# x also in channel-major form, rstd applied after the products, x/B/C in units of 1024 tokens: the front stage of a hybrid decoder layer

## What was changed

The host hands x over a second time with channels on partitions (`xpt`, `xot`, `xst`; each k is 128 channels x 1024 tokens). The transposes of x on TensorE are gone: `hTp` and `hT` are x times the norm's weight in bf16, without rstd. The sum of squares comes from squares that are added up over k and multiplied by a matrix of ones on TensorE in float32, so that rstd stands on every partition (`rstdB`); it is multiplied in where the x/B/C products leave PSUM (`dve_ev`). For the products that come out with tokens on partitions (dt, k, v, q, z), rstd is turned to a column (`rcol`) and given as the scale of their copies or activations; for q the rope tables are multiplied by it too. x/B/C are computed in 22 units of 1024 tokens and two banks. The first four units (but for the last half of the fourth) are accumulated k by k while the prefix x arrives, from weights loaded in the same order. Own x is cast by GpSimd. VectorE takes the first copy of a unit, ScalarE the copies of the own transposed x and B and the halo, GpSimd the whole sample conv, now in groups of four channel blocks, of which the third group falls in the q stage. k and v are handled in batches of four tiles. The residual x is loaded token by token later on, as before.

```diff
-    xpv = din("xpv", [HALF, D])
     xs = din("xs", [TS, D])
+    xpt = din("xpt", [128, NK, HALF])
+    xot = din("xot", [128, NK, HALF])
+    xst = din("xst", [128, NK * TS])
...
+    NP, NX = 10, 22
+    CC = list(range(10)) + list(range(12))
+    UB = [0, 2, 4, 6] + [(0, 2, 6)[i % 3] for i in range(6)] + [(0, 2)[i % 2] for i in range(12)]
...
-    def pe_xb(n, ring=FR):
-        g, cc = ORDER[n]
-        wcol = ks(wxb[cc // 4][:, cc % 4])
-        src = hTp[:, :, g * 512:(g + 1) * 512] if g < 2 else hT[:, :, (g - 2) * 512:(g - 1) * 512]
-        b = pe_bank(ring, ('xb', n), ('act.tap', n))
-        pe_acc(bank(b), wcol, ks(src)).then_inc(*sig('pe.xb', n))
...
+    def pe_unit_bank(n, half):
+        b = UB[n] + half
+        old = B.freed[b]
+        B.freed[b] = ('dve.conv', 'ev', n)
+        if old is not None and not (half == 1 and old[0:2] == ('dve.conv', 'ev')):
+            pe.wait_ge(*at(*old))
+        return b
...
+    def pe_unit_k(n, half, k):
+        src = hTp[:, k, half * 512:(half + 1) * 512] if n < NP else hT[:, k, half * 512:(half + 1) * 512]
+        cc = CC[n]
+        return pe.matmul(bank(UB[n] + half), lhsT=wxb[cc // 4][:, cc % 4, k], rhs=src, start=(k == 0), stop=(k == NK - 1))
...
+    def pe_unit(n):
+        if n < NP:
+            if n >= 4:
+                pe.wait_ge(*at(XW[n], 'xw', n))
+        for half in range(2):
+            pe_unit_bank(n, half)
+            for k in range(NK):
+                if n == NP and half == 0:
+                    pe.wait_ge(*at('pool.cv', k))
+                i = pe_unit_k(n, half, k)
+        i.then_inc(*sig('pe.xb', n))
...
+    def pe_start():
+        for n in range(3):
+            pe_unit_bank(n, 0)
+            pe_unit_bank(n, 1)
+        pe_unit_bank(3, 0)
+        for k in range(NK):
+            pe.wait_ge(*at('act.sq' if k % 2 else 'dve.acc', 'cv', k))
+            if k in XG:
+                pe.wait_ge(*at(XGSEM[XG.index(k)], 'x0', k))
+            for n in range(4):
+                for half in range(1 if n == 3 else 2):
+                    i = pe_unit_k(n, half, k)
+                if k == NK - 1 and n < 3:
+                    i.then_inc(*sig('pe.xb', n))
+        pe.wait_ge(*at('cst', 'cst'))
+        pe.wait_ge(*at('dve.acc', 'p', NK - 1))
+        for half in range(2):
+            if half == 1:
+                pe.wait_ge(*at('act.rs', 'ln', 'p', 0))
+            pe.matmul(bank(7), lhsT=onesf, rhs=acc_p[:, half * 512:(half + 1) * 512], start=True, stop=True).then_inc(*sig('pe.ss', 'p', half))
+        pe.wait_ge(*at('act.rs', 'ln', 'p', 1))
+        pe_unit_bank(3, 1)
+        for k in range(NK):
+            i = pe_unit_k(3, 1, k)
+        i.then_inc(*sig('pe.xb', 3))
...
+    def pe_ss_own():
+        pe.wait_ge(*at('dve.acc', 'o', 14))
+        pe.wait_ge(*at('pool.cv', 'acc', 15))
+        for half in range(2):
+            b = pe_bank(rsel['r'], ('ss', 'o', half), ('act.rs', 'ln', 'o', half))
+            c = slice(half * 512, (half + 1) * 512)
+            pe.matmul(bank(b), lhsT=onesf, rhs=acc_a[:, c], start=True, stop=False)
+            pe.matmul(bank(b), lhsT=onesf, rhs=acc_b[:, c], start=False, stop=True).then_inc(*sig('pe.ss', 'o', half))
+        pe.wait_ge(*at('dve.acc', 's'))
+        b = pe_bank(rsel['r'], ('ss', 's'), ('act.rs', 'ln', 's'))
+        pe.matmul(bank(b)[:, 0:TS], lhsT=onesf, rhs=acc_s, start=True, stop=True).then_inc(*sig('pe.ss', 's'))
...
-    def act_xb(n):
-        cc = ORDER[n][1]
-        b = bank(B.of[('xb', n)])
-        act.wait_ge(*at('pe.xb', n))
-        if n >= 2:
+    def act_tap(n):
+        cc = CC[n]
+        cb = cbuf[n % 2]
+        if n >= NP:
+            if cc >= 10:
+                act.wait_ge(*at('dve.acc', 'ch'))
+            else:
+                act.wait_ge(*at('act.tap', 'h2', cc))
             act.wait_ge(*at('dve.conv', n - 2))
-            act.wait_ge(*at('pool.halo', n - 2))
-        act.activation(out=cbuf[n % 2][:, 3:515], in_=b, func=AF.Copy).then_inc(*sig('act.cb', n))
+            act.activation(out=cb[:, 0:3], in_=halo[:, cc, :], func=AF.Copy).then_inc(*sig('act.tap', 'h1', n))
+        act.wait_ge(*at('dve.conv', 'ev', n))
         if n >= 2:
             act.wait_ge(*at('act.xc', n - 2))
-        act.activation(out=cacc[n % 2], in_=b, func=AF.Identity, scale=cw[:, cc, 3:4],
+        act.activation(out=cacc[n % 2], in_=cb[:, 3:3 + HALF], func=AF.Identity, scale=cw[:, cc, 3:4],
                        bias=cw[:, cc, 4:5]).then_inc(*sig('act.tap', n))
+        act.activation(out=(halo if n < NP else och)[:, cc, :], in_=cb[:, HALF:HALF + 3], func=AF.Copy).then_inc(*sig('act.tap', 'h2', n))
 
...
+    def act_xst(n):
+        cc = CC[n]
+        d = xs_t[:, 0:8, cc * 128:(cc + 1) * 128] if cc < 8 else Bt[:, 0:8, (cc - 8) * 128:(cc - 7) * 128]
+        act.wait_ge(*at('pe.xtr', n))
+        if n == NP:
+            act.wait_ge(*at('pe.kvp', 'kv', 9))
+        act.activation(out=d, in_=bankb(B.of[('xtr', n)]).rearrange("p (t c) -> p t c", t=8), func=AF.Copy).then_inc(*sig('act.xst', n))
...
+    def act_sq(k):
+        act.wait_ge(*at('pool.cv', k))
+        act.activation(out=xslot_o[k], in_=xslot_o[k], func=AF.Square).then_inc(*sig('act.sq', 'o', k))
...
+    def act_rstd(tag):
+        r = rstdB_s if tag == 's' else rstdB
+        if tag == 'o':
+            act.wait_ge(*at('dve.conv', 'ev', NP - 1))
+            act.wait_ge(*at('dve.acc', 'r3'))
+            act.wait_ge(*at('pe.ss', 'rc', 'p'))
+        if tag == 's':
+            act.wait_ge(*at('pe.ss', 's'))
+            act.activation(out=r, in_=bank(B.of[('ss', 's')])[:, 0:TS], func=AF.Ln, scale=1.0 / D, bias=eps_t).then_inc(*sig('act.rs', 'ln', 's'))
+        else:
+            for half in range(2):
+                act.wait_ge(*at('pe.ss', tag, half))
+                b = 7 if tag == 'p' else B.of[('ss', tag, half)]
+                act.activation(out=r[:, half * 512:(half + 1) * 512], in_=bank(b), func=AF.Ln, scale=1.0 / D,
+                               bias=eps_t).then_inc(*sig('act.rs', 'ln', tag, half))
+        act.wait_ge(*last('act'))
+        act.activation(out=r, in_=r, func=AF.Exp, scale=-0.5).then_inc(*sig('act.rs', 'rstd', tag))
...
+    def dve_ev(n):
+        dve.wait_ge(*at('act.rs', 'rstd', 'p' if n < NP else 'o'))
+        dve.wait_ge(*at('pe.xb', n))
+        if n >= 2:
+            dve.wait_ge(*at('act.tap', 'h2', n - 2))
+            dve.wait_ge(*at('dve.conv', n - 2))
+        tt(cbuf[n % 2][:, 3:3 + HALF], ps[:, UB[n] * 512:UB[n] * 512 + HALF], rstdB, ALU.mult, 'dve.conv', 'ev', n)
...
     def dve_conv(n):
-        cc = ORDER[n][1]
+        cc = CC[n]
         cb, acc = cbuf[n % 2], cacc[n % 2]
-        dve.wait_ge(*at('pool.h1', n))
         dve.wait_ge(*at('act.tap', n))
+        if n >= NP:
+            dve.wait_ge(*at('act.tap', 'h1', n))
         for k in range(3):
-            dve.scalar_tensor_tensor(out=acc, in0=cb[:, k:k + 512], scalar=cw[:, cc, k:k + 1], in1=acc, op0=ALU.mult,
+            dve.scalar_tensor_tensor(out=acc, in0=cb[:, k:k + HALF], scalar=cw[:, cc, k:k + 1], in1=acc, op0=ALU.mult,
                                      op1=ALU.add).then_inc(*sig(*(('dve.conv', n) if k == 2 else ('dve.step',))))
             if k < 2:
                 vchain()
 
...
+    def dve_add(k):
+        dve.wait_ge(*at('act.sq', 'o', k))
+        vchain()
+        tt(acc_a, xslot_o[k], xslot_o[0] if k == 2 else acc_a, ALU.add, 'dve.acc', 'o', k)
...
+        for k in range(NK + 1):
+            if k < NK and k % 2 == 0:
+                dve.wait_ge(*at(XSEM[k], 'xp', k))
+                dve.tensor_scalar(out=hTp[:, k], in0=xslot_p[k], scalar1=nrms[:, 0, k:k + 1], scalar2=None,
+                                  op0=ALU.mult).then_inc(*sig('dve.acc', 'cv', k))
+            if k >= 2:
+                dve.wait_ge(*at('act.sq', 'p', k - 1))
+                vchain()
+                tt(acc_p, xslot_p[k - 1], xslot_p[0] if k == 2 else acc_p, ALU.add, 'dve.acc', 'p', k - 1)
...
+    def pool_cv(k):
+        pool.wait_ge(*at(XOSEM[k], 'xo', k))
+        if k < NK:
+            pool.tensor_scalar(out=hT[:, k, 0:HALF], in0=xslot_o[k], scalar1=nrms[:, 0, k:k + 1], scalar2=None,
+                               op0=ALU.mult).then_inc(*sig('pool.cv', k))
+        else:
+            ptt(hT[:, :, HALF:TALL], xslot_o[k].rearrange("p (k t) -> p k t", k=NK), bc(nrms[:, 0, :].unsqueeze(2), [128, NK, TS]),
+                ALU.mult, 'pool.cv', 's')
...
+    def pool_add(k):
+        pool.wait_ge(*at('act.sq', 'o', k))
+        if k > 3:
+            pool.wait_ge(*at('pool.cv', 'acc', k - 2))
+        ptt(acc_b, xslot_o[k], xslot_o[1] if k == 3 else acc_b, ALU.add, 'pool.cv', 'acc', k)
...
+    def pool_convs(g):
+        cb, acc = cbs[g % 2], accs[g % 2]
+
+        def w(k):
+            return bc(cw[:, 4 * g:4 * g + 4, k].unsqueeze(2).unsqueeze(3), [128, 4, 16, 4])
+        pool.wait_ge(*at('dve.xss', 'evs', g))
+        pool.wait_ge(*at('pool.cs', 'halo', g))
```

(227 more changed lines are left out.)

632 lines of the change are left out of this document (296 added, 336 removed).

## What the kernel has to compute

```python
def rmsnorm(x, w):
    xf = x.astype(jnp.float32)
    y = xf * lax.rsqrt(jnp.mean(xf * xf, axis=-1, keepdims=True) + EPS)
    return (y * w.astype(jnp.float32)).astype(x.dtype)

def causal_conv(xbc, buf, w, bias):
    T = xbc.shape[1]
    xp = jnp.concatenate([buf.astype(xbc.dtype), xbc], axis=1)
    out = bias
    for k in range(CONV_WIDTH):          # 4
        out = out + xp[:, k:k + T] * w[k]
    return jax.nn.silu(out), xp[:, -(CONV_WIDTH - 1):]

def mixer(h, ...):                       # h = rmsnorm(x, norm_mix), D_MODEL = 2048
    proj = h @ lp['w_in']
    z, xbc, dt_raw, q, k, v = jnp.split(proj, [s1, s2, s3, s4, s5], axis=-1)
    xbc, conv_new = causal_conv(xbc, conv0, lp['conv_w'], lp['conv_b'])   # 1536 channels: x 1024, B 256, C 256
    ...  # SSD scan over x, B, C, dt; sliding-window attention over q, k, v; output projection

def layer(x, ...):
    mix, ... = mixer(rmsnorm(x, lp['norm_mix']), ...)
    x = x + mix
    x = x + cross_attn(rmsnorm(x, lp['norm_x']), mk, mv, lp)
    x = x + ffn(rmsnorm(x, lp['norm_ffn']), lp)
```

## Where the time went without the edit

| | us |
|---|---|
| median of 3 runs | 1952.85 (1852.29 to 1997.31) |
| lowest of the runs | 1852.29 |
| span of the profiled execution, slowest core (7) | 1847.9 |
| spans of the 8 cores | 1832.6 to 1847.9 |
| TensorE busy | 1717.1 (93%) |
| VectorE busy | 722.2 (39%) |
| ScalarE busy | 534.3 (29%) |
| GpSimd busy | 366.9 (20%) |
| the first product of the q projection starts at | 306.3 |

### Its profile

The page is one execution under the profiler, slowest core; times in us unless marked ns, Lnnn a source line. Parts: engine busy times, 40 slices in busy tenths (PEclk is TensorE's granted clock), DMA queues, the critical chain, the costliest instruction groups (busy, mean ns, idle before and its releaser), DMA issues.

```text
span 1847.9 us, 34330 instructions; the slowest of 8 cores (1832.6 to 1847.9 us)
## 1 busy us (share of the span) xinstructions
PE 1717.1 (93%) x12958; PEld 981.5 (53%) x12958; DVE 722.2 (39%) x1438; ACT 534.3 (29%) x837; POOL 366.9 (20%) x578
## 2 busy tenths in 40 slices
PE   1888889979998999879999999999999999999996
PEld 1444555434443445544446854478446844674473
DVE  2676776538884225164112311123112411241137
ACT  5676544237783056353010000100000000001004
POOL 0211211038883011120110200102010201120100
PEclk9999999989997999889999999999999999999998
DMA  9761234232336987961541733437242724272444
GB/s 220 142 165 42 47 54 75 45 90 81 104 98 144 204 174 144 157 109 24 92 75 31 119 54 68 75 53 126 46 69 38 124 46 69 47 115 46 69 93 193
DMA packets 66143, 173.97 MB, mean 94 GB/s; under 512 B 8224, under 2 KB 13088, under 8 KB 62368
## 3 DMA queue, kind: packets, MB, share of 16 engines
q0 software_dynamic: 49344, 111.24, 36.7%
q1 hardware_dynamic: 15776, 60.40, 10.2%
q10 hardware_dynamic: 864, 0.15, 0.0%
HBM read 263.58 MB, written 21.42 MB: 154 GB/s over the span
## 4 chain that ended last, share of the span: by engine, by line
PE 79%; DVE 7%; DMA 5%; issue 4%; ACT 3%; DVEq 0%; POOL 0%; SPq 0%; ACTq 0%; POOLq 0%
PE ps L507 67%; PE ps L654 3%; PE ps L666 2%; DMA xine<-xpv 2%; DMA wblk<-cm 1%; PE ps L522 1%; DMA wd<-w_down 1%; DVE cacc L1677 1%; DVE ymix L1915 1%; DMA xin<-xo 1%; DVE yA L1607 1%; PE ps L732 1%; PE ps L735 1%; DVE h0f L1607 1%; ACT xn L1172 1%
## 5 line engine op out<-in xcount | busy, mean ns | idle before, releaser
L507 PE MATMUL ps<-mixT,wg 128*128 128x512 bf16 (+1 forms) x2112 | 347.7, 318 | 2.1 <-DVE mixT L1607 2.1
L507 PE MATMUL ps<-mixT,wu 128*128 128x512 bf16 (+1 forms) x2112 | 346.0, 317 | 0.0
L1574 ACT ACTIVATE sg<-ps 128x512 f32<-128x512 f32 (+1 forms) x132 | 62.4, 473 | 858.8 <-PE ps L507 855.2
L1607 DVE TENSOR_TENSOR aT<-sg,ps 128x512 bf16<-128x512 f32 (+1 forms) x132 | 70.3, 532 | 569.8 <-PE ps L507 569.3
L507 PE MATMUL ps<-wd,aT 128*128 128x256 bf16 x2432 | 271.0, 273 | 6.2 <-DVE aT L1607 3.5
L507 PEld LDWEIGHTS ps<-wd,aT 128*128 128x128 bf16 x2432 | 235.6, 98 | 34.0 <-issue 7.2
L507 PEld LDWEIGHTS ps<-mixT,wg 128*128 128x128 bf16 x2112 | 161.7, 98 | 169.3 <-issue 4.5
L507 PEld LDWEIGHTS ps<-mixT,wu 128*128 128x128 bf16 x2112 | 161.3, 98 | 165.9
L1607 DVE TENSOR_TENSOR resid<-resid,ps 128x256 f32<-128x256 f32 (+2 forms) x344 | 157.3, 463 | 184.5 <-PE ps L507 182.1
L507 PE MATMUL ps<-wblk,mixT 128*128 128x512 bf16 (+1 forms) x576 | 128.3, 382 | 0.0
L2375 POOL DMA_DIRECT2D wg<-w_gate x88 | 46.9, 555 | 388.0 <-PE ps L507 372.5
(11 more groups left out here) (327 smaller groups left out, 1911.3 us busy)
## 6 DMA issues: line engine op xcount, KB each, us to landing
wg<-w_gate POOLq DMA_DIRECT2D x88, 256.0 KB, 6.8
wu<-w_up POOLq DMA_DIRECT2D x88, 256.0 KB, 9.5
wd<-w_down POOLq DMA_DIRECT2D x50, 320.0 KB, 6.5
xin<-xo SPq DMA_DIRECT2D x8, 1024.0 KB, 5.9
h0f<-sssm SPq DMA_DIRECT2D x16, 512.0 KB, 4.3
s_ssm<-h0f SPq DMA_DIRECT2D x16, 512.0 KB, 4.7
wblk<-w_out POOLq DMA_DIRECT2D x16, 512.0 KB, 13.8
xin<-xo SPq DMA_DIRECT2D x32, 256.0 KB, 10.0
```

Source lines behind the costliest of these rows:

```text
L507: i = pe.matmul(out, lhsT=lhs[k], rhs=rhs[k], start=(k == 0), stop=(k == n - 1))
L1574: act.activation(out=sg[k % 2][:, 0:gsz], in_=bank(B.of[('fg', n, c2, gi)])[:, 0:gsz], func=AF.Silu).then_inc(*sig('act.sg', n, c2, gi))
L1607: dve.tensor_tensor(out=out, in0=in0, in1=in1, op=op).then_inc(*sig(*(mark or ('dve.step',))))
```

## Timing with the edit

The edit cost 1.2% of the run time.

The change made the kernel slower: 1872.37 us (1870.79 to 1873.54) against 1848.19 us (1847.00 to 1852.29), a ratio of 1.0122 with an interval of 1.0098 to 1.0145. The median of the three runs given ahead lies higher (1952.85 us) because in some executions one die runs at a lower clock; those are left out on both sides.

The account below looks back on a forecast made before the run. TensorE was taken to bound the kernel, front gains passing to the end: 67 + 191 = 258, plus 20 gives front end 278, 28 us earlier; less 3 at the q stage, 1852 - 25 = 1827 us, range 1804 to 1856.

Parts of the forecast that it names:

- VectorE at 7 to 8 us a unit in the prefix, as fast as TensorE: Front, prefix units: VectorE's three taps, one more eviction pass, copies and adds take 7 to 8 us, as much as TensorE.
- 20 us for GpSimd's casts, the own rstd and dips of the clock together: Front: VectorE's load, own rstd, GpSimd's casts and clock dips add 20 us to 258, so the front ends at 278.
- The start: in earnest at 67 us: Front's start: x and weights in by 55 us, then the rstd chain; TensorE goes on at 67 us, 30 us done.
- TensorE's work of 221 us: Front: 234.3 us busy, less 21.4 for transposes of x, plus 8 for added work, leaves about 221 us.
- The 16 more transposes of conv output: Front, TensorE: extra transposes, counted with float32 products with ones and some small ones in 8 us of added work.
- Own units behind the prefix without waits: Front after 67 us: TensorE's remaining 191 us would run to 258 us without a wait.
- 3 us back in the q stage: Start of the q stage: 3 us of the gain lost, as ScalarE waits for the sample conv on GpSimd.
- The way named for the other side: Front: GpSimd and VectorE share one pace, units every 10 us, front 45 us later, kernel 1872 us; no separate chance.

## Afterwards

### Why the prediction was wrong

The forecast was 1827 us from 1852; the time was 1872. It had the front end 28 us earlier, at 278 us, and gave 3 us back behind it. Medians over the cores put the end of the front at 310 us and 19 us of loss behind it. The main cause is that VectorE, not TensorE, paced the front after the change, and that VectorE was slowed by what ran on GpSimd beside it, sums of squares and casts: with the sums left out the kernel took 1.005 instead of 1.012 of the time before, 13 of the 22 us. The rest is a stall at the turn to the q stage and a lower clock in the stage behind it.

- **VectorE at 7 to 8 us a unit in the prefix, as fast as TensorE, and 20 us for GpSimd's casts, the own rstd and dips of the clock together: this step failed.** TensorE's units 4 to 9 took 72 us on core 1, 12 each, with VectorE busy for 71 of the 74 us from 76 us on. VectorE took a unit out of PSUM every 5.5 us at first, and the last four of the prefix every 11.8 us (medians). In these four on core 1 the taps took 27.3 us, where they would take 16.2 alone, and VectorE's own sums of squares 11.6, where they would take 6.1. Without that growth 7.7 us a unit are left (an estimate from these rows): VectorE's own work was sized right, and what it loses beside GpSimd, 4 us a unit, was missing. Three taps take 4.05 us alone; beside the sums of own squares that the change gave to GpSimd they took 5 to 10.5 us. From VectorE's first copy out of PSUM to the first own product it took 74.3 us in the changed kernel, 65.8 with GpSimd's sums left out and 66.3 with its casts moved to ScalarE; a kernel with neither was not run. Without the sums the first q product came at 292.9 instead of 310.1 us, 3 of these 17 us being there before the first sum ran; with the casts moved it came at 301.0, and the kernel took 1.009. The Trainium skill, page "SBUF — State Buffer", section "SBUF: two separate sides", has a lock on the read side that GpSimd and a VectorE instruction with two SBUF inputs hold in turn for a whole instruction; a tap and a sum are such a pair, and 10.52 us for taps of 4.05 beside sums of 7.9 agrees with it. Beside casts, which read too and took 3.5 to 3.9 us instead of 2.84, three taps mostly grew by 0.6 to 1.0 us only, and once by 3.8; there the trace mostly shows less than such a block.
- **The start: in earnest at 67 us.** It was 75 on core 1. x had come by 54 us, as forecast, but the weights of the first four units, which share the DMA engines with it, landed last, at 63 us, with 28 products still to do. With x held back behind the weights the sum of squares began 5 us earlier, and nothing of it was left at the end.
- **TensorE's work of 221 us.** It was 233.5 on core 1, as before (232.8). The transposes of x went (20.6 us there), and the float32 products and the turning of rstd took 13.1 us, where 8 were put. The 16 more transposes of conv output that stand in these 8 do not exist: there are 160 in the front of either kernel. The rest is the clock: the mean granted clock was 0.87 in the first 76 us (1.00 before) and 0.88 from there to the own units (0.93 before). 704 products of 512 columns took 173.8 us (165.9 before); at 3.45 us for 16 they would take 151.8. Idle time alone does not account for the clock: in the first 76 us TensorE was busy for 34.7 us at 0.87, and before the change for 35.7 us at 1.00.
- **Own units behind the prefix without waits.** From the first own to the first q product it took 160 us against 146. Two waits are of program order: 7.4 us for a copy by ScalarE while only two banks were free for side work, and 4.8 us for VectorE's copy of keys. With GpSimd's sums left out it took 154 us.
- **3 us back in the q stage.** The stage took 10 us more and the SSD stage 9. VectorE came to the turn with some 10 us of work (sample keys, the split of the cumulated steps) behind its last unit, and TensorE was busy for 19.0 of the stage's first 26 us where it had been for all 26. Doing the split two units earlier and the keys' transposes one q product later gave 3 us in the q stage and, at once, 8 us in the SSD stage (161.5 us, clock 0.98 instead of 0.93). That the loss there is one of clock is shown, by the core that escaped it in the same execution as well; by what path the turn decides on it, is not.

The way named for the other side (GpSimd and VectorE share one pace, units of 10 us, front 45 us later, 1872 us) had the mechanism of the front, with units of 12 us. That its 1872 us met the measured time is in part luck: only 32 of its 45 us came in the front, and what made up for them, the stall at the turn and the clock behind it, were no part of it.

With casts on ScalarE, x behind the weights and the turn relieved the kernel ran at 0.9996 of the time before: first q product 5 us earlier, q stage 7.5 us longer, SSD stage within 1 us. Handing x over channel-major is worth about nothing here with these three edits. They do not mend all of it: the sums stayed on GpSimd, and what it is worth without them was not measured.

### What to carry to other kernels

When a change takes work off the engine that bounds a stage, add up the next engine anew, unit by unit, with what runs on GpSimd beside it: three VectorE instructions with two SBUF operands were up to 2.6 times as long there, and one of 1.23 us took 4.86. Look at what an in-order engine has behind its last unit when the next stage begins; here some 10 us of backlog went with a q stage 10 us longer and a lower clock in the stage after. Compare stages by core, with the clock beside them, before a longer stage is put down to its instructions. And look at when the first instruction that an edit touches begins: what was gained before it is not the edit's.

### What was not expected of the hardware

- Three taps of 128x1024 float32: 4.05 us alone, 6.00 us beside one two-input sum on GpSimd, 10.52 us beside three.
- A stage of 1043 products with no long waits took 160.7 or 168.7 to 170.3 us on cores of one execution, at clocks of 0.99 and 0.92 to 0.94, and 161.3 to 161.7 us on all of them once the turn before it was eased. Its length went with the time that the clock stood at its lower level in it: 3 us of that for 160.7 us, 20 for 168.7, 27 for 170.1 to 170.3.
- While 8.4 MB of x went through one queue, weights issued at 1.6 to 5 us on another landed between 22 and 63 us.
